# Four more experts staged in bf16, no barrier around the expert stage, and the residual's tiles loaded one expert later

**Profile.** One profiled execution on the slowest core, in us unless ns is written; L12 is line 12 of the kernel. 1 busy time (PEld: TensorE's weight loads), 2 busy tenths in 40 slices (PEclk: granted clock), 3 DMA queues, 4 the chain that ended last, 5 costly groups with the idle time before them and its releaser, 6 DMA issues.

```text
span 1528.6 us, 31216 instructions; the slowest of 8 cores (1489.1 to 1528.6 us)
## 1 busy us (share of the span) xinstructions
PE 1137.4 (74%) x10083; PEld 747.2 (49%) x10204; DVE 794.8 (52%) x1492; ACT 608.9 (40%) x1393; POOL 596.8 (39%) x642
## 2 busy tenths in 40 slices
PE   2979999997757777748991797977977987988300
PEld 1545655554434555525671565655655655665200
DVE  1446777774455678865438433433333432442278
ACT  2656667774546797663430121111111211111033
POOL 1225565662322257744244354333334333432100
PEclk9999999999955699869985898998999999999755
DMA  9777677679778668786751399999999999998898
GB/s 188 168 160 151 137 151 150 144 155 148 136 161 187 175 97 155 153 159 214 248 205 44 113 170 222 194 227 232 187 229 228 185 225 223 206 209 181 293 303 333
DMA packets 89160, 284.45 MB, mean 186 GB/s; under 512 B 24064, under 2 KB 58112, under 8 KB 80684
## 3 DMA queue, kind: packets, MB, share of 16 engines
q0 software_dynamic: 31712, 172.57, 58.4%
q1 hardware_dynamic: 57292, 109.89, 22.9%
HBM read 539.76 MB, written 114.82 MB: 428 GB/s over the span
## 4 chain that ended last, share of the span: by engine, by line
PE 41%; DMA 33%; issue 9%; DVE 8%; POOL 4%; ACT 4%; DVEq 0%; POOLq 0%; SPq 0%; ACTq 0%
DMA YT<-arena 19%; PE p_pf L462 11%; DMA KS<-arena 4%; PE p_pf L1855 3%; PE p_pf L1867 3%; DMA out<-arena 3%; PE p_pf L493 2%; PE p_pb L1263 2%; DMA arena<-w_in 2%; PE p_pb L1420 2%; PE p_pf L1878 2%; PE p_pf L1409 2%; PE p_pf L518 1%; PE p_pf L1411 1%; DVE arena L1324 1%
## 5 line engine op out<-in xcount | busy, mean ns | idle before, releaser
L462 PE MATMUL p_pf<-arena 128*128 128x512 bf16 x976 | 232.5, 386 | 13.2 <-DMA arena<-w_in 7.4
L1855 PE MATMUL p_pf<-arena 128*128 128x192 bf16 x2048 | 192.4, 255 | 58.5 <-DVE arena L1983 58.5
L1855 PEld LDWEIGHTS p_pf<-arena 128*128 128x128 bf16 x2048 | 182.2, 101 | 70.5 <-issue 61.9
L1942 ACT ACTIVATE arena<-p_pf 128x192 f32<-128x192 f32 x128 | 42.3, 331 | 282.6 <-PE p_pf L1855 210.7
L462 PEld LDWEIGHTS p_pf<-arena 128*128 128x128 bf16 x1024 | 97.0, 99 | 116.6 <-issue 15.1
L1762 POOL DMA_INDIRECT arena<-ew,arena x30 | 31.1, 1036 | 248.8 <-PE p_pf L1905 240.5
L1324 POOL TENSOR_TENSOR arena<-arena 128x512 bf16<-128x512 bf16 x74 | 90.1, 1219 | 80.2 <-ACT arena L1311 79.4
L1311 ACT ACTIVATE arena<-p_pf,arena 128x1024 bf16<-128x1024 f32 x96 | 105.2, 1113 | 31.5 <-PE p_pf L1230 31.0
L2010 DVE COPY arena<-p_pf 128x512 f32<-128x512 f32 x60 | 39.7, 689 | 140.5 <-DMA YT<-arena 129.2
L1867 PE MATMUL p_pf<-arena 128*128 128x512 bf16 x450 | 109.1, 397 | 3.1 <-issue 2.0
L1263 PE MATMUL p_pb<-arena 128*64 128x128 bf16 (+1 forms) x1280 | 69.4, 252 | 37.9 <-DVE arena L1324 22.3
(11 more groups left out here) (264 smaller groups left out, 2407.1 us busy)
## 6 DMA issues: line engine op xcount, KB each, us to landing
arena<-ew POOLq DMA_DIRECT2D x20, 3072.0 KB, 36.1
WS<-ew POOLq DMA_DIRECT2D x48, 768.0 KB, 9.6
arena<-WS POOLq DMA_DIRECT2D x12, 3072.0 KB, 30.9
arena<-xw SPq DMA_DIRECT2D x48, 512.0 KB, 4.3
arena<-YT SPq DMA_DIRECT2D x16, 1024.0 KB, 11.0
H<-arena SPq DMA_DIRECT2D x16, 512.0 KB, 5.1
arena<-H SPq DMA_DIRECT2D x16, 512.0 KB, 16.1
out<-arena SPq DMA_DIRECT2D x16, 512.0 KB, 9.7
```

The costliest lines, as they stand in the source:

```text
L462: ins = e.matmul(t[:, 0:c1 - c0], lhsT=xnT[i % 2][:, c, :], rhs=wtile[c0][:, c, :], start=(c == 0), stop=(c == 7))
L1855: ins = e.matmul(pf[u % 3][:, t * 256:t * 256 + CAP], lhsT=w[:, c, fc * 128:(fc + 1) * 128], rhs=xT[ex % 2][:, c, :], start=(c == 0), stop ...
L1942: e.activation(out=sgb[q % 2][:, 0:CAP], in_=pf[u % 3][:, 0:CAP], func=AF.Silu).then_inc(a_sl, 1)
```

**Starting point.**

| | before |
| --- | --- |
| median of 3 runs | 1528.37 us (1524.8 to 1551.81) |
| profiled execution | 1530.17 us |
| its span, slowest core (core 0) | 1528.6 us |
| spans of the eight cores | 1489.1 to 1528.6 us |
| TensorE busy | 1137.4 us, 74% |
| VectorE / ScalarE / GpSimd busy | 52% / 40% / 39% |
| software DMA queue | 172.57 MB, 58.4% of 16 engines' span |
| hardware DMA queue | 109.89 MB, 22.9% |
| HBM read / written | 539.76 MB / 114.82 MB |

**Reference program.**

```python
h = x
u = _rmsnorm(h, norm1_w[l])
proj = u @ w_in[l]
...
mixed = jnp.concatenate([gla_out, att_out], axis=-1)
h = h + mixed @ w_out[l]
u = _rmsnorm(h, norm2_w[l])
# _hier_moe: top-1 of 4 groups, then top-2 of the 8 experts inside it (32 experts)
# expert: (silu(x @ w_gate[e]) * (x @ w_up[e])) @ w_down[e], D = 1024, d_ff = 512
moe = _hier_moe(u.reshape(B * S, D), ...)
h = h + moe.reshape(B, S, D)
return _rmsnorm(h, final_norm_w)
```

**Patch.**

`PRE` has 16 experts where it had 12, so there are 64 casts where there were 48: 36 in stage A (27 before), two in three of four iterations from 8 to 23, 5 in G, 17 in B (16 before), and 6 at the end of C, ahead of the first gathers in the same queue. Casts past stage A count on a semaphore of their own, for which GpSimd waits before it loads expert 17. Both gates are gone. SyncE waits for the scatters itself ahead of F's first load. The residual's tiles are loaded when expert 30 is done, not expert 29. In C one product of the placement moves from VectorE to GpSimd, the token weights are computed after the placement, ScalarE copies the last but one tile's transposes earlier, and GpSimd loads expert 0 after its first normalization and expert 2 after the stores of `U2D`.

```diff
--- before.py
+++ after.py
@@ -98,10 +98,10 @@
     U2D = dscr("U2D", [OWN, D], BF16)
     YT = dscr("YT", [2 * OWN, D], F32)
 
-    PRE = (0, 1, 2, 3, 7, 10, 13, 16, 19, 22, 25, 28)
-    CAST_A = tuple(range(5, 32))
+    PRE = (0, 1, 2, 3, 5, 8, 10, 12, 15, 17, 19, 21, 24, 26, 28, 30)
+    CAST_A = tuple(sorted([4, 5, 6, 7] + list(range(8, 24)) + [n + 0.5 for n in range(8, 24) if n % 4 != 3] + [25, 27, 29, 31]))
     CAST_G = (2, 5, 8, 11, 13)
-    CAST_B = tuple(range(1, 48, 3))
+    CAST_B = tuple(range(1, 48, 3)) + (47,)
     WS = dscr("WS", [len(PRE), 128, 12 * D], BF16)
 
     NCOL = 52 * 1024 - 64
@@ -340,6 +340,7 @@
 
 
         c_sp, c_pool, c_win, c_dve = sem("c_sp"), sem("c_pool"), sem("c_win"), sem("c_dve")
+        c_cast, CAST0 = c_win, 48
         c_pre, c_n1, c_late, c_band = sem("c_pre"), sem("c_n1"), sem("c_late"), sem("c_band")
         c_fn = sem("c_fn")
 
@@ -765,6 +766,9 @@
                                            in1=E1.rearrange("p (a c) t -> p a (c t)", a=2), op0=ALU.mult, op1=ALU.mult).then_inc(d_qd, 1)
 
         NCA, NCG, NCB = len(CAST_A), len(CAST_A) + len(CAST_G), len(CAST_A) + len(CAST_G) + len(CAST_B)
+        NCC = 4 * len(PRE)
+        LATE = next(x for x in PRE if 4 * PRE.index(x) + 4 > NCA)
+        assert LATE > NBUF
 
         def cast(e, m, done):
             k, r = m // 4, m % 4 * 32
@@ -817,6 +821,9 @@
                 if n < NTW:
                     b0, b1 = blocks(n)
                     kv = qk32[n % 2][:, 2:4, :].rearrange("p c t -> p (c t)").unsqueeze(1)
+                    for m in range(NCA):
+                        if CAST_A[m] == n + 0.5:
+                            cast(e, m, c_pre)
                     e.wait_ge(a_qk, n + 1)
                     e.wait_ge(a_E, n + 1)
                     if n > 0:
@@ -1053,7 +1060,7 @@
             e.wait_ge(c_late, C_LATE)
             for k in range(NTO):
                 if k in CAST_G:
-                    cast(e, NCA + CAST_G.index(k), c_pre)
+                    cast(e, NCA + CAST_G.index(k), c_cast)
                 e.wait_ge(a_sig, k + 1)
                 e.tensor_tensor(out=sgg[k % NSG], in0=sgg[k % NSG], in1=gnbc, op=ALU.mult).then_inc(pl_sg, 1)
 
@@ -1352,7 +1359,7 @@
         def pool_B(e):
             for n in range(NIT):
                 if n % 2 == 1 and n // 2 in CAST_B:
-                    cast(e, NCG + CAST_B.index(n // 2), c_pre)
+                    cast(e, NCG + CAST_B.index(n // 2), c_cast)
                 if by_pool(n):
                     mask(e, n, 1, 2, pl_mk)
 
@@ -1444,7 +1451,9 @@
             ins.then_inc(p_rk, 1)
 
             for s in range(2 * NTO):
-                e.wait_ge(d_op, s + 4)
+                e.wait_ge(d_op, s + 3)
+                if s == 0:
+                    e.wait_ge(pl_ov, 2 * NX + 5)
                 for t, tk, n, lhs in ((pf[2], pf[4], NCL, ohp[:, s, 0:128]), (pf[3], pf[5], NEXP, ohp[:, s, 128:256])):
                     ins = e.matmul(t[:, 0:2 * n].rearrange("p (v q) -> p v q", v=2), lhsT=lhs, rhs=rhs_t[:, s, :, 0:n], start=(s == 0), stop=(s == 2 * NTO - 1))
                     if s >= NTO:
@@ -1452,9 +1461,18 @@
             ins.then_inc(p_rk, 1)
 
         def act_C(e):
+            def turned(j):
+                if j > 1:
+                    e.wait_ge(p_rt, j - 1)
+                for half in range(2):
+                    e.wait_ge(p_tu, 2 * j + half + 1)
+                    e.activation(out=u2Tf[j % 2][:, half * 4:half * 4 + 4, :].rearrange("p c t -> p (c t)"), in_=pf[4 + half][:, :], func=AF.Copy).then_inc(a_u2T, 1)
+
             for tb in range(4):
                 inverse(e, tb)
             for n in range(NTO + 1):
+                if n == NTO - 1:
+                    turned(n - 1)
                 if n < NTO:
                     b = n % 2
                     e.wait_ge(d_h2, 2 * (n + 1))
@@ -1467,13 +1485,8 @@
                     e.activation(out=rs2[:, b:b + 1], in_=ss2[:, b:b + 1], func=AF.Ln, scale=1.0 / D, bias=epsc).then_inc(a_rs, 1)
                     e.wait_ge(a_rs, 3 * n + 2)
                     e.activation(out=rs2[:, b:b + 1], in_=rs2[:, b:b + 1], func=AF.Exp, scale=-0.5).then_inc(a_rs, 1)
-                if n > 0:
-                    j = n - 1
-                    if j > 1:
-                        e.wait_ge(p_rt, j - 1)
-                    for half in range(2):
-                        e.wait_ge(p_tu, 2 * j + half + 1)
-                        e.activation(out=u2Tf[j % 2][:, half * 4:half * 4 + 4, :].rearrange("p c t -> p (c t)"), in_=pf[4 + half][:, :], func=AF.Copy).then_inc(a_u2T, 1)
+                if 0 < n < NTO - 1 or n == NTO:
+                    turned(n - 1)
             e.wait_ge(d_rt, 2)
             e.activation(out=r_ex4, in_=r_dg, func=AF.Exp).then_inc(a_rt, 1)
             e.wait_ge(d_rt, 14)
@@ -1545,28 +1558,31 @@
                 e.wait_ge(a_rt, 1)
                 e.tensor_reduce(out=r_gs, in_=r_ex4, axis=AX.X, op=ALU.add).then_inc(d_rt, 1)
 
-                e.wait_ge(d_rt, 28)
+                e.tensor_tensor(out=r_mb, in0=r_oa, in1=down(rvec[:, 92:124], NTO), op=ALU.mult).then_inc(d_rt, 1)
+                e.tensor_tensor(out=r_mb2, in0=r_ob, in1=down(rvec[:, 92:124], NTO), op=ALU.mult).then_inc(d_rt, 1)
+                e.wait_ge(d_rt, 30)
+                e.tensor_reduce(out=r_e[:, 0:NTO], in_=r_mb, axis=AX.X, op=ALU.add).then_inc(d_rt, 1)
+                e.tensor_reduce(out=r_e[:, NTO:], in_=r_mb2, axis=AX.X, op=ALU.add).then_inc(d_rt, 1)
+                e.wait_ge(d_rt, 32)
+
+            def token_weights(n):
+
...
             def place():
 
-                n = 37
+                n = 32
                 e.memset(r_cum[0], 0.0).then_inc(d_rt, 1)
                 e.memset(r_cum[1], 0.0).then_inc(d_rt, 1)
                 e.wait_ge(p_rk, 1)
@@ -1616,7 +1632,6 @@
                 e.tensor_tensor(out=r_eq, in0=down(trib[:, 512:512 + NCL], 2 * NTO), in1=across(r_q, NCL), op=ALU.is_equal).then_inc(d_op, 1)
                 e.wait_ge(d_op, 1)
                 e.tensor_scalar(out=rhs_t[:, :, 1, :], in0=r_eq, scalar1=rvec[:, 90:91], scalar2=None, op0=ALU.mult).then_inc(d_op, 1)
-                e.tensor_tensor(out=rhs_t[:, :, 0, :], in0=r_eq, in1=across(trib[:, 574:606], NCL), op=ALU.mult).then_inc(d_op, 1)
                 for s in range(2 * NTO):
                     e.tensor_scalar(out=ohp[:, s, :], in0=trib[:, 256:512], scalar1=r_p[:, s:s + 1], scalar2=None, op0=ALU.is_equal).then_inc(d_op, 1)
                 e.tensor_tensor(out=r_ge, in0=across(rvec[:, 60:90], NEXP), in1=down(cum, NOV), op=ALU.is_ge).then_inc(d_rt, 1)
@@ -1678,14 +1693,16 @@
                 e.wait_ge(st_h2[b], 16 * (NTO // NH))
             e.wait_ge(p_cg, 2 * NTO)
             place()
+            token_weights(62)
 
         def pool_C(e):
 
-            e.wait_ge(c_pre, 16 * NCB)
-            e.wait_ge(p_U, NIT)
-            load_expert(e, 0)
             for tb in range(4):
                 normalized(e, tb, True, pl_mk)
+                if tb == 0:
+                    e.wait_ge(c_pre, 16 * NCA)
+                    e.wait_ge(p_U, NIT)
+                    load_expert(e, 0)
             e.wait_ge(d_nrm2, NRM[3, 3][0])
             e.wait_ge(pl_mk, NPM + NRM[3, 3][1])
             for t in xa + xb + xv:
@@ -1705,14 +1722,18 @@
             e.wait_ge(a_rs, 3 * NTO)
             for b in range(NH):
                 e.wait_ge(st_h2[b], 16 * (NTO // NH))
-            load_expert(e, 2)
-            e.memset(wovr[1], 0.0).then_inc(pl_ov, 1)
             e.wait_ge(pl_u2, NTO)
             for b in range(NU):
                 e.wait_ge(st_u2[b], 16 * len(range(b, NTO, NU)))
+            load_expert(e, 2)
+            for m in range(NCB, NCC):
+                cast(e, m, c_cast)
+            e.memset(wovr[1], 0.0).then_inc(pl_ov, 1)
             e.wait_ge(d_lg, NTO)
             e.wait_ge(a_rs, 3 * NTO)
             e.memset(wovr[0], 0.0).then_inc(pl_ov, 1)
+            e.wait_ge(d_op, 1)
+            e.tensor_tensor(out=rhs_t[:, :, 0, :], in0=r_eq, in1=trib[:, 574:606].unsqueeze(2).broadcast_to([128, 2 * NTO, NCL]), op=ALU.mult).then_inc(pl_ov, 1)
 
         ld_w = [sem("ld_w%d" % i) for i in range(NBUF)]
         ld_ov, ld_xb = sem2("ld_ov"), sem2("ld_xb")
@@ -1778,7 +1799,7 @@
                                          bounds_check=bt, oob_is_err=False).then_inc(ld_xv[ex % NX], 16)
 
             e.wait_ge(d_wrow, 7)
-            e.wait_ge(pl_ov, 2 * NX + 4)
+            e.wait_ge(pl_ov, 2 * NX + 5)
             gather_rows(0)
             gather_w(0)
             gather_rows(1)
@@ -1792,6 +1813,8 @@
                 if has_ov(ex + 2):
                     gather_w(ex + 2)
                 if ex + NBUF < NEXP:
+                    if ex + NBUF == LATE:
+                        e.wait_ge(c_cast, CAST0 + 16 * (NCC - NCA))
                     load_expert(e, ex + NBUF)
                     gather_rows(ex + NBUF)
                 e.wait_ge(d_y, DN0[ex] + 3)
@@ -1804,12 +1827,10 @@
                     e.wait_ge(d_y, DN0[ex] + 5)
```

(23 more changed lines are left out.)

**After the run.** Run time went up by 1.4%.

The change made the kernel slower: 1552.9 us median (1543.1 to 1603.5, 4 runs) against 1528.5 us (1524.8 to 1551.8, 4 runs). The ratio is 1.0136, 95% interval [1.0072, 1.0199], which is 21 us more. In some executions of any of these kernels the cores of one die run slower: ratios leave such executions out, and in the profiled one of the changed kernel (1603.5 us) it was the first die, so its rows are read from core 4, on the other.

A forecast was written before the change was run, and what follows sets the result against it. The sixteen DMA engines, their software queue full, were taken to bound the kernel while the experts run. Savings of 29 + 4 + 1 less 8 and 3 gave 23 to 25 us from 1528.4: 1504 us, range 1480 to 1530.

The forecast's parts named there:

- the likeliest case: Whole kernel: a time within 2% of before, chance 0.58, beside 0.35 for faster and 0.07 for slower by over 2%.
- Expert stage: While the experts run: four direct float32 loads become staged bf16 loads, counted as 29 us saved.
- the 9 us worked out: Expert loads: a staged one takes 10 us of queue time, a direct one 19 us; four swaps save at most 36 us.
- The discount for the ends of the stage: Experts: the queue isn't full at the stage's start and end, so 29 us are counted, not 36 us.
- First stage: Sixteen iterations get 28 casts, not 16; DMA share rises from near 0.7 to about 1; late loads and stores cost 8 us.
- the prediction's own 5.5 us of all engines for a cast: First stage before the change: 14 casts took 40.9% of 190 us, 5.5 us each.
- strongest way to the other side: First stage: full queues delay every tile's stores, 3 us in each of sixteen iterations, 48 us; the kernel takes 1535 us.
- Router's stage: Placement chain: one 2.1 us product goes from VectorE to GpSimd, four short operations move behind it; 4 us saved.
- six casts ahead of the first gathers: Behind the second stage: six casts fill idle engines but may hold back the first gathers, 3 us lost.
- End: Before the last norm: a 4.2 us drain goes, the later residual takes about 3 us back; 1 us in the sum.
- the late residual: Kernel's end: the residual's 8 MB, started some 11 us later, take about 3 us back.

**Why the prediction was wrong.**

The change stages four more of 32 experts' weights in bf16 ahead of the expert stage, by sixteen more casts of a quarter expert; it also drops the barriers around the expert stage, moves the residual's loads one expert later and reorders the router's stage. The prediction was 1504 us, 24 us faster, in a range of 1480 to 1530 us. The kernel became 21 us slower by the ratio (1.0136; medians 1552.9 and 1528.5 us). That is within 2% of before, which the prediction had as the likeliest case, but on the other side and outside its range.

The main cause is the DMA traffic of the added casts in the first stage: it ends at 455.6 us instead of 409.6 us, and the 38.6 us that the expert stage wins don't pay for it. With twelve of the 36 casts of that stage reduced to one partition of 32, but all their instructions in place, it ended at 404.4 us and the kernel took 1504 us, where the kernel before took 1528.1 us. That this is the predicted time is chance: in that run the expert stage won 38 us, not 29, and the first 5 us, and other stages lost some 15.

Step by step, the sum that was predicted beside what was measured (medians of eight cores):

- Expert stage, predicted 29 us won, measured 38.6 us. The stage was bound by the full queue throughout, and a swap of a float32 load for a staged one was worth 9.6 us, near the 9 us worked out. The discount for the ends of the stage was not called for.
- First stage, predicted 8 us lost, measured 46 us. This is the step that failed. The prediction had seen that 28 casts instead of 16 in the sixteen iterations with the core's own tiles lift the DMA share from 0.7 to about 1, and had priced that like a small delay. Fifteen of these iterations took 256.9 us instead of 205.0, 52 us more. Casts and SyncE's transfers share the engines; the store of the gates landed in 17.3 us instead of 2.9 us (core 4), its buffer was not free in time, and VectorE waited for this store and the one of the keys for 43 to 51 us on every core, TensorE behind it. On core 4 four iterations of 24 to 27 us make the loss, and the ten others take about as long as before. The rest of the stage was 5 us longer ahead of them and 10 us shorter behind them, where four casts stood instead of seven.
- The sum of the demand could have warned. At the prediction's own 5.5 us of all engines for a cast, 1.75 casts in an iteration take 9.6 us and SyncE's transfers 3.9 us (28.5% of 13.7), 13.5 of 13.7 us: nothing is left. The 5.5 us were one core's; by the same division the eight cores had 5.2 to 6.8 us a cast in the same execution, which gives 13.0 to 15.8 us. Even the upper end is only 2 us too much, and 3.5 us were lost. The rest is not in that division, since the engines were not even full, at a DMA share of 0.86 to 0.91: while VectorE waits for a late store, SyncE issues nothing and the share sinks to 0.54.
- The prediction's strongest way to the other side, 3 us in each of sixteen iterations, had the mechanism and nearly the size. It was given too small a chance, and a wrong time: 48 us in place of 8 in its sum make 1544 us, not 1535.
- What a cast costs depends on where it stands. With the 36 casts spread evenly over the first stage, 20 instead of 15 of them fell in the fifteen iterations above, and these took 205.6 us: five more cost nothing. But the part ahead of them, with seven casts instead of five, was 12 us longer, the part behind, with nine instead of seven, 13 us, the stretch from there to the second stage 13 us, and the second stage began 36 us late. Nine more casts cost 4 to 5 us each with either placing, and a cast earns 2.4 us in the expert stage (38.6 us for sixteen), so both are a loss. The iterations behind are shorter, 8.4 us, and one cast in each (5.2 to 6.8 us) with SyncE's 2.7 us fills them, by an estimate that no run isolates. A placing with 20 casts in these fifteen iterations and four behind them was not run.
- Between the attention stage and the output projection nothing was predicted and 8 us were lost: the last cast stands ahead of the load of `w_out` in the same queue, and that load took 25.0 us instead of 15.7 us. With the old casts the stretch took 20.7 us again.
- Router's stage, predicted 4 us won by a product moved to GpSimd and short operations moved behind the placement, and 3 us lost by six casts ahead of the first gathers; measured 2.6 us lost in all. VectorE is held in this stage until a GpSimd memset ends, before and after. Behind the memset the stage is 5.5 us shorter (35.5 us instead of 41.0), so the 4 us were won, although not by the product: the VectorE product beside it took 4.06 us instead of 0.74, more than the 2.2 us that left. But the memset ends 8.6 us later. With the old casts it still ended 6.1 us later, and the change puts both memsets behind the stores of `U2D`, where the first had stood ahead of them (no run puts that back alone); the other 2.5 us go with the six casts, which occupy GpSimd for 2.9 us ahead of the memsets. The gathers themselves were not held back: those on the chains landed in 3.4 to 4.7 us, after 3.4 to 5.0 us before. So the 3 us were about right, by luck, for another reason.
- End, predicted 1 us won (a drain of 4.2 us gone, 3 us for the late residual), measured 3.6 us lost. Without the barrier and with the residual loaded as early as before the end is 3 us shorter (89.0 us after the last scatter, not 92.0). The late load takes 9.6 us (98.6 us against 89.0, both with the old casts), since its 8 MB are in the queue ahead of the expert results that the last norm reads. The engines are nearly idle at the place that it left: 0.20 busy in 1415 to 1425 us on core 4 of the changed kernel.

The measured terms add up: 38.6 less 46, 8.1, 2.6, 3.6 and small change is 22 us lost, beside 21 us by the ratio. Medians of parts need not add up so well, and the second die alone gives 13 us.

**What to carry to other kernels.**

Price added DMA work by the stretch it goes to: the share that is free there, and the landing time of the transfers whose buffers are on the path, not by the mean share of the stage. Add up the demand of one iteration, all queues: here 20 casts in fifteen iterations of 13.7 us, five more than before, were free, and 25 cost 52 us. A prefetch that moves work from a full queue to such a stretch can cost more there than it saves. Before putting off a load, see whether the engines are idle where it stands and full where it would go.

**What the runs showed of the hardware.**

Background casts delay foreground transfers before the engines count as full, and the delay costs nothing until a buffer is missed. Over 120 to 340 us of all eight cores, the 128 KB store of the gates landed in 1.7 to 2.9 us at DMA shares of 0.66 to 0.79 (before), in 3.6 to 6.4 us at 0.81 to 0.86 (casts spread, where seven of eight cores kept their pace) and in 5.8 to 20.1 us at 0.86 to 0.91 (change).

A VectorE instruction can be held by GpSimd until GpSimd's instruction ends. A copy of 32 float32 elements in each partition, begun 5.65 us into a memset, took 4.74 us instead of 0.18 and ended 0.03 us after the memset. A tensor-by-scalar product of 1984 bf16 elements took 4.06 us instead of 0.74 beside a GpSimd product of 3.49 us. Not every instruction is held: a float32 tensor-by-tensor product and a reduction of 512 elements, just ahead of the copy and beside the same memset, took their usual 0.69 us. The Trainium skill, "SBUF — State Buffer", section "Who interferes with whom", says that a VectorE instruction in a mode that takes both port pairs, which copies and tensor-by-scalar instructions can enter, contends with GpSimd, and that whoever issues first keeps the shared pair for its whole instruction while the other is blocked. The trace agrees for the copy. For the product it fits if GpSimd's issued first, which the records don't settle: VectorE's begins 0.04 us ahead of GpSimd's and ends 0.5 us after it.
